# Second block reordered: state space setup earlier, all eight gate panels in one row, attention heads spread over them

### Which function is being tuned?

```python
h = rms_norm_2(x, attn_norm_g[i])
proj = h @ w_in[i] + b_in[i]
q, k, v, u, gate_attn, gate_ssm = jnp.split(proj, SPLIT_POINTS, axis=-1)
...
attn = sliding_window_attention(q, k, v, attn_sinks[i])
y = s5_ssm(u, ssm_a_re[i], ssm_a_im[i], ssm_log_dt[i], ssm_b_re[i], ssm_b_im[i],
           ssm_c_re[i], ssm_c_im[i], ssm_d[i])
y_val, y_gate = jnp.split(jax.nn.gelu(y, approximate=False) @ w_glu[i] + b_glu[i], 2, axis=-1)
ssm = y_val * jax.nn.sigmoid(y_gate)
merged = (jax.nn.sigmoid(gate_attn) * (attn @ w_branch_attn[i])
          + jax.nn.sigmoid(gate_ssm) * (ssm @ w_branch_ssm[i]))
x = x + merged @ w_out[i]
```

### What does the change do?

The setup of the state space model (`ssm_setup`) becomes side work of the first down projection, and its part for the outputs is split off (`ssm_outputs_setup`) and follows the first half's inputs. The four gate panels of the state space branch move ahead of the attention branch's products, directly behind the four gate panels of the attention, and the heads are now stepped once per piece over these eight panels, no longer 10 times per 8 pieces over four. `MIDWAY` goes from 12 to 10. Three of the branch products then stand between the gates and `glu`, the fourth between `glu` and the last products. The `q2` panels become dense. Buffers move to make this possible: the norm's rows, the setup's vectors and scratch, and a copy of the biased v. ScalarE's and VectorE's programs are reordered in the same way (VectorE's is shown).

```diff
@@ -42,7 +42,7 @@
 SLOTS = 4
 AHEAD = 3
 PIECES = 4
-MIDWAY = 12
+MIDWAY = 10
 TWO_PI = 2.0 * np.pi
 
 
@@ -204,43 +204,47 @@
...
-        self.FW = sb("norm_rows", [P, D], R + 88 * K)
+        self.FW = sb("norm_rows", [P, 4, 2 * PANEL], A + 16 * K)
+        self.SV = sb("ssm_vectors", [P, 32, ST], R + 92 * K)
+        self.POW = sb("a_powers", [P, 2, ST, BLK], R + 94 * K)
+        self.BTR = sb("bbT_re", [P, 4, P], R + 96 * K)
+        self.BTI = sb("bbT_im", [P, 4, P], R + 98 * K)
+        self.TMP = sb("setup_scratch", [P, 512], R + 88 * K)
-        self.SCR = sb("ssm_scratch", [P, 1024], R + 63 * K)
-        self.POW = sb("a_powers", [P, 2, ST, BLK], R + 67 * K)
-        self.BTR = sb("bbT_re", [P, 4, P], R + 69 * K)
-        self.BTI = sb("bbT_im", [P, 4, P], R + 71 * K)
-        self.SV = sb("ssm_vectors", [P, 32, ST], R + 77 * K)
-        self.MG = sb("merged", [P, TT, D], R + 79 * K)
         self.GS = sb("ssm_gates", [P, TT, D], R)
+        self.VV = sb("v_biased", [P, TT, KVH2 * DH2], R + 36 * K + 512)
+        self.SCR = sb("ssm_scratch", [P, 1024], H + 26 * K)
+        self.MG = sb("merged", [P, TT, D], H + 34 * K)
...
@@ -275,11 +279,11 @@
         self.kv2 = self.panel(w, KCOL2, 256, whole, "act", "act")
         gate = lambda first, p: self.panel(w, QKVU2 + first + p * PANEL, PANEL, whole, "dve", "dve")
         self.gate_attn = [gate(0, p) for p in range(4)]
-        self.branch_attn = [self.panel(t["w_branch_attn_2"][0], p * PANEL, PANEL, [4, 4], "dve", "dve")
-                            for p in range(4)]
-        self.gate_ssm = [gate(D, p) for p in range(3)]
+        self.gate_ssm = [gate(D, p) for p in range(4)]
+        branch = lambda p: self.panel(t["w_branch_attn_2"][0], p * PANEL, PANEL, [4, 4], "dve", "dve")
+        self.branch_attn = [branch(p) for p in range(3)]
         self.glu = [self.panel(t["w_glu_2"][0], p * SSMW, SSMW, [2, 2], "dve", "dve") for p in range(2)]
-        self.gate_ssm.append(gate(D, 3))
+        self.branch_attn.append(branch(3))
         self.branch_ssm = [self.panel(t["w_branch_ssm_2"][0], p * PANEL, PANEL, [2, 2], "dve", "dve") for p in range(4)]
         self.out2 = self.residual(t["w_out_2"][0], whole)
         up = t["w_up_2"][0]
@@ -495,30 +499,28 @@
 
         self.residual(plan.out1, (m.MH, m.ML), side, rows=False, turn=True)
         self.ffn(plan.ffn1, side, False)
+        side.add(self.ssm_setup())
         self.residual(plan.down1, (m.HH, m.HL), side, rows=True, turn=True)
 
-        side.add(self.ssm_setup())
         self.panel(plan.u2, X, side)
-        side.add(self.ssm_first_half())
+        side.add(self.ssm_first_half(), self.ssm_outputs_setup())
         for pan in plan.q2:
-            self.panel(pan, X, side)
+            self.panel(pan, X, side, dense=True)
         self.panel(plan.kv2, X, side)
         side.add(self.attention2())
-        for pan in plan.gate_attn:
-            self.panel(pan, X, side, dense=True)
+        for pan in plan.gate_attn + plan.gate_ssm:
+            self.panel(pan, X, side)
         side.finish()
         pe.wait_ge(ev.attention[1]["outT_lo"], HEADS2 // 2)
-        for pan in plan.branch_attn:
-            self.panel(pan, (m.OH2, m.OL2), side)
         for p in range(3):
             if p == 2:
                 side.add(self.ssm_end())
-            self.panel(plan.gate_ssm[p], X, side)
+            self.panel(plan.branch_attn[p], (m.OH2, m.OL2), side)
         side.finish()
         for pan in plan.glu:
             self.panel(pan, (m.GEH, m.GEL), side)
         side.add(self.glu_turned())
-        self.panel(plan.gate_ssm[3], X, side)
+        self.panel(plan.branch_attn[3], (m.OH2, m.OL2), side)
         side.finish()
         pe.wait_ge(ev["turned_lo"], self.turns)
         for p, pan in enumerate(plan.branch_ssm):
@@ -859,7 +861,7 @@
         pe.wait_ge(ev["dt_rows"], 1)
         self.tr(self.bank(0)[:, 0:ST], m.SROW[:, :]).then_inc(ev["dt_turned"])
         self.free(0, "dt_ready", 1)
-        for _ in range(7):
+        for _ in range(9):
             yield
         pe.wait_ge(ev["bb_ready"], 2)
         for b, src in enumerate((m.BBR, m.BBI)):
@@ -869,6 +871,10 @@
             inst.then_inc(ev["bb_turned"])
             self.free(b, "bbT", b + 1)
             yield
+
+    def ssm_outputs_setup(self):
+        pe, ev, m = self.pe, self.ev, self.m
+        yield
         pe.wait_ge(ev["loaded_c_proj"], 64)
         for i in range(2):
             ps = self.bank(2 + i)
@@ -1518,34 +1525,34 @@
 
         self.residual(plan.out1, side, rows=False, turn=KD)
         self.ffn(plan.ffn1, side, False)
+        side.add(self.ssm_setup())
         self.residual(plan.down1, side, rows=True, turn=2 * KD)
 
-        side.add(self.ssm_setup())
         self.panel(plan.u2, side)
-        side.add(self.ssm_first_half())
+        side.add(self.ssm_first_half(), self.ssm_outputs_setup())
         for pan in plan.q2:
-            self.panel(pan, side)
+            self.panel(pan, side, dense=True)
         self.panel(plan.kv2, side)
         side.add(self.attention2())
         for p, pan in enumerate(plan.gate_attn):
-            self.panel(pan, side, dense=True)
+            self.panel(pan, side)
             self.add_bias(pan, p, m.MG, p)
+        for p, pan in enumerate(plan.gate_ssm):
+            self.panel(pan, side)
+            self.add_bias(pan, 4 + p, m.GS, p)
         side.finish()
-        for p, pan in enumerate(plan.branch_attn):
-            self.panel(pan, side)
-            self.branch2(pan, p, m.MG)
         for p in range(3):
             if p == 2:
                 side.add(self.ssm_end())
-            self.panel(plan.gate_ssm[p], side)
-            self.add_bias(plan.gate_ssm[p], 4 + p, m.GS, p)
+            self.panel(plan.branch_attn[p], side)
+            self.branch2(plan.branch_attn[p], p, m.MG)
         side.finish()
         for p, pan in enumerate(plan.glu):
             self.panel(pan, side)
             self.glu(pan, p)
         side.add(self.glu_turned())
-        self.panel(plan.gate_ssm[3], side)
-        self.add_bias(plan.gate_ssm[3], 7, m.GS, 3)
+        self.panel(plan.branch_attn[3], side)
+        self.branch2(plan.branch_attn[3], 3, m.MG)
         side.finish()
         for p, pan in enumerate(plan.branch_ssm):
             self.panel(pan, side)
@@ -2010,8 +2017,8 @@
-        sc1 = m.SCR[:, 0:256].rearrange("p (s h) -> p s h", h=GROUP)
-        sc2 = m.SCR[:, 256:512].rearrange("p (s h) -> p s h", h=GROUP)
+        sc1 = m.TMP[:, 0:256].rearrange("p (s h) -> p s h", h=GROUP)
+        sc2 = m.TMP[:, 256:512].rearrange("p (s h) -> p s h", h=GROUP)
...
@@ -2022,13 +2029,13 @@
             inst.then_inc(ev["bb_ready"])
             dve.wait_ge(ev["bb_ready"], 1 if dst is m.BBR else 2)
             yield
-        yield
-        yield
-        step(dve.memset(m.CTR[:, :, :], 0.0))
-        dve.memset(m.CTI[:, :, :], 0.0).then_inc(ev["c_zeroed"])
-        yield
-        yield
         yield from self.ssm_powers(V(ABR), V(ABI))
+
+    def ssm_outputs_setup(self):
+        self.dve.memset(self.m.CTR[:, :, :], 0.0)
+        self.dve.memset(self.m.CTI[:, :, :], 0.0).then_inc(self.ev["c_zeroed"])
+        for _ in range(3):
+            yield
 
     def ssm_powers(self, a_re, a_im):
         dve, m, step = self.dve, self.m, self.step
```

More of the change, by code:

```diff
@@ L206, in on_chip @@
         self.CG = sb("conv_gelu", [P, 2, S], R + 96 * K)
-        self.FW = sb("norm_rows", [P, D], R + 88 * K)
-        self.TOK2 = sb("projected2", [P, TT, QKVU2], R)
[L210 to L222, removed]
-        self.SCR = sb("ssm_scratch", [P, 1024], R + 63 * K)
@@ L224, in on_chip @@
-        self.POW = sb("a_powers", [P, 2, ST, BLK], R + 67 * K)
-        self.BTR = sb("bbT_re", [P, 4, P], R + 69 * K)
-        self.BTI = sb("bbT_im", [P, 4, P], R + 71 * K)
-        self.CTR = sb("cT_re", [P, ST, 2 * GROUP], R + 73 * K)
-        self.CTI = sb("cT_im", [P, ST, 2 * GROUP], R + 75 * K)
-        self.SV = sb("ssm_vectors", [P, 32, ST], R + 77 * K)
-        self.MG = sb("merged", [P, TT, D], R + 79 * K)
-        self.GROW = sb("gate_bias_rows", [P, 2, PANEL], R + 95 * K)
-        self.BRE = sb("b_re", [P, ST, GROUP], R + 14 * K)
@@ L233, in on_chip @@
[L233 to L238, removed]
-        self.GS = sb("ssm_gates", [P, TT, D], R)
-        self.GLU = sb("glu", [P, TT, 2 * SSMW], R + 16 * K)
-        self.GBR = sb("b_glu_rows", [P, 2 * SSMW], R + 24 * K)
@@ L242, in on_chip @@
-        self.SH = sb("ssmT_hi", [P, 4, S], R + 53 * K, F32R)
-        self.SL = sb("ssmT_lo", [P, 4, S], R + 57 * K, F32R)
+        self.FW = sb("norm_rows", [P, 4, 2 * PANEL], A + 16 * K)
[3 more added lines that the diff above has]
+        self.BTI = sb("bbT_im", [P, 4, P], R + 98 * K)
+        self.BRE = sb("b_re", [P, ST, GROUP], A + 8 * K)
+        self.BIM = sb("b_im", [P, ST, GROUP], A + 9 * K)
@@ new lines, in on_chip @@
+        self.BBR = sb("bb_re", [P, ST, 2 * GROUP], A + 10 * K)
+        self.BBI = sb("bb_im", [P, ST, 2 * GROUP], A + 12 * K)
```

(85 more changed lines are left out.)

### What does the profiler show before the change?

One profiled execution on the slowest core, in us unless ns is written; L12 is line 12 of the kernel. 1 busy time (PEld: TensorE's weight loads), 2 busy tenths in 40 slices (PEclk: granted clock), 3 DMA queues, 4 the chain that ended last, 5 costly groups with the idle time before them and its releaser, 6 DMA issues.

```text
span 3011.5 us, 32088 instructions
## 1 busy us (share of the span) xinstructions
PE 2917.8 (97%) x13201; PEld 2388.6 (79%) x13201; DVE 1675.3 (56%) x1935; ACT 1325.6 (44%) x1638; POOL 270.2 (9%) x369
## 2 busy tenths in 40 slices
PE   8999999999999999999999998796999999999998
PEld 6888887888888888888888776575788888888886
DVE  4464645555555545545455567654755666666444
ACT  5444445444445444444354444342544444444443
POOL 0000000000000000000000029595100000000000
PEclk9999999999999999999999999898999999999999
DMA  6555453555555555555555643253555555555563
GB/s 228 195 168 196 148 194 130 187 191 192 189 186 186 191 190 187 190 188 187 203 193 188 189 145 119 88 183 98 191 191 182 183 194 181 183 191 188 184 204 126
DMA packets 277407, 536.72 MB, mean 178 GB/s; under 512 B 17218, under 2 KB 19710, under 8 KB 277006
## 3 DMA queue, kind: packets, MB, share of 16 engines
q1 hardware_dynamic: 266400, 528.52, 53.1%
q10 hardware_dynamic: 10861, 6.17, 0.8%
HBM read 532.55 MB, written 2.10 MB: 178 GB/s over the span
## 4 chain that ended last, share of the span: by engine, by line
PE 88%; POOL 5%; DVE 4%; ACT 2%; issue 1%; DMA 0%; ACTq 0%; DVEq 0%
PE panels L547 28%; PE panels L549 28%; PE panels L548 28%; PE side L565 2%; DVE weights_lo L1582 1%; POOL ssm_states L420 1%; POOL scan_step L412 1%; POOL ssm_states L419 1%; POOL scan_step L415 1%; POOL ssm_states L437 1%; POOL ssm_scratch L435 1%; ACT weights_hi L1077 0%; ACT probabilities L1289 0%; POOL merged L448 0%; DVE probabilities L1857 0%
## 5 line engine op out<-in xcount | busy, mean ns | idle before, releaser
L1582 DVE TENSOR_TENSOR weights_lo<-weights,weights_hi 128x1024 fp32r<-128x1024 f32 (+1 forms) x1032 | 1259.5, 1226 | 1047.2 <-ACT weights_hi L1077 1042.6
L1077 ACT ACTIVATE weights_hi<-weights 128x1024 fp32r<-128x1024 f32 (+1 forms) x1032 | 1064.8, 1035 | 1175.1 <-PE panels L549 1161.8
L547 PE MATMUL panels<-weights_hi,xT_hi 128*128 128x512 f32 (+1 forms) x2752 | 1091.4, 397 | 3.8 <-DVE xT_lo L1630 1.9
L549 PE MATMUL panels<-weights_hi,xT_lo 128*128 128x512 f32 (+1 forms) x2752 | 1076.0, 391 | 0.0
L548 PE MATMUL panels<-weights_lo,xT_hi 128*128 128x512 f32 (+1 forms) x2752 | 1075.2, 391 | 0.0
L547 PEld LDWEIGHTS panels<-weights_hi,xT_hi 128*128 128x128 f32 x2752 | 521.5, 190 | 117.1 <-issue 8.7
L549 PEld LDWEIGHTS panels<-weights_hi,xT_lo 128*128 128x128 f32 x2752 | 521.0, 189 | 109.4
L548 PEld LDWEIGHTS panels<-weights_lo,xT_hi 128*128 128x128 f32 x2752 | 522.2, 190 | 103.1 <-issue 0.2
L547 PE MATMUL panels<-weights_hi,hiddenT_hi 128*128 128x512 f32 x704 | 275.3, 391 | 1.5 <-DVE hiddenT_lo L1786 1.5
L549 PE MATMUL panels<-weights_hi,hiddenT_lo 128*128 128x512 f32 x704 | 274.3, 390 | 0.0
L548 PE MATMUL panels<-weights_lo,hiddenT_hi 128*128 128x512 f32 x704 | 274.2, 390 | 0.0
(11 more groups left out here) (306 smaller groups left out, 2091.4 us busy)
## 6 DMA issues: line engine op xcount, KB each, us to landing
weights<-in_w_in SPq DMA_DIRECT2D x164, 1024.0 KB, 5.0
weights<-in_w_up SPq DMA_DIRECT2D x88, 1024.0 KB, 5.0
weights<-in_w_ffn_gate SPq DMA_DIRECT2D x44, 1024.0 KB, 5.2
weights<-in_w_ffn_up SPq DMA_DIRECT2D x44, 1024.0 KB, 5.2
weights<-in_w_out SPq DMA_DIRECT2D x32, 1024.0 KB, 5.1
weights<-in_w_ffn_down SPq DMA_DIRECT2D x32, 1024.0 KB, 5.1
weights<-in_w_down SPq DMA_DIRECT2D x32, 1024.0 KB, 5.1
weights<-in_w_ffn_down SPq DMA_DIRECT2D x16, 768.0 KB, 4.2
```

What stands on the lines that cost most here:

```text
L547: pe.matmul(acc, a, wh, start=k0 + k == 0, stop=False)
L549: inst = pe.matmul(acc, b, wh, start=False, stop=k0 + k == total - 1)
L1077: self.act.activation(self.m.HI[:, g % PIECES, 0:n], raw, ACT.Copy).then_inc(self.ev["hi_split"])
L1582: self.dve.tensor_tensor(m.LO[:, ring, 0:n], raw, m.HI[:, ring, 0:n].bitcast(F32), ALU.subtract).then_inc(self.ev["lo_split"])
```

### What were the times without the change?

| what | before |
|---|---|
| median of 3 runs | 3012.62 us (3010.48 to 3013.44) |
| profiled execution | 3012.8 us, span 3011.5 us |
| TensorE matmul busy | 2917.8 us, 97% |
| VectorE busy | 1675.3 us, 56% |
| ScalarE busy | 1325.6 us, 44% |
| GpSimd busy | 270.2 us, 9% |
| granted TensorE clock, mean | 0.986 |

### Did it help?

Change in run time: -1.2%.

The kernel after takes 2973.2 us (median of 4 runs, 2972.43 to 2973.53) against 3011.55 us before on the same chip (3008.1 to 3013.44): a ratio of 0.9875, 95% interval 0.9863 to 0.9886, or 38 us less. The profiled execution took 2972.43 us, span 2971.2 us, 40.3 us less than the span before. The same 13201 matmuls are busy for 2900.2 us, 17.6 us less than before, at a mean granted clock of 0.993; the other 22.7 us are time in which TensorE stood still.

What follows compares the result with a forecast made beforehand. TensorE was taken to bound the kernel, with only its stalls and lowered clock between about 1750 and 2090 us to win. Heads 26, setup 4 and scan 8, less 5 us lost, sum to 33 us saved: 2979 us, range 2962 to 2996.

Steps and rivals of the forecast that it cites:

- the bare tail: Heads left over with no panel between them: eight panels offer 64 steps for about 46, saving about 10 us.
- the length of the scan: Second scan's second half: 132 us from the last inputs to TensorE's release, set against 116 us of cover.
- the setup: State space setup leaves the stretch 1750 to 1800 us, where 4.4 us are idle at clock 0.90: 4 us saved.
- Heads covered by panels: Attention heads over eight gate panels, two whole pieces of cover each: 10 us tail, 10 us stalls, 6 us clock.
- the stalls: TensorE's stalls among the heads: 10 us saved, some kept because VectorE is busy 17.18 of 20 us.
- the clock: TensorE's lowered clock among the heads (0.83, and 0.79 in the tail): 6 us saved.
- The place of the inputs: Second scan: second half's inputs end at step 35 of 64, leaving 29 pieces (77 us) of the 116 us cover.
- The wait for the scan: TensorE's wait for the second scan falls from 22.7 to about 15 us, with 116 us covered: 8 us saved.
- Costs: Behind glu the turn has a panel half as long over it, and loads of c follow closer: 5 us lost.
- The way to slower: Late second-half inputs make the scan outlast its cover by over 60 us, VectorE limiting every head: 3025 us; slower 0.04.

### Why was the prediction right or wrong?

The forecast was 33 us saved (2979 us, 2962 to 2996); measured are 38 us (2973.2 us). The direction and the range held. Two of its steps did not, the bare tail and the length of the scan, and a third was much too small, the setup. The total came out near by luck: the terms that belong to the new order were put at 29 us (26 for the heads, 8 for the wait, 5 lost) and the order brought 21; the rest was put at 4 us and brought 18.

**The main cause.** TensorE waits for the second scan before the change and after it (22.7 and 22.1 us), so from the inputs of the scan's second half on, the end is set by a chain: inputs, scan, panels behind the scan. After the change panel work worth one gate panel, 21.3 us, less stands behind the scan (68.0 us from TensorE's release to the last branch product, 91.7 before). That is the largest part of the 40.3 us between the two traces. With nothing changed but this one gate panel put back behind glu, and a branch product of half its size moved ahead, the kernel took 2988.8 us: 15.6 of the 38 us were lost. With the whole order put back it took 2994.6 us. The rest of the gain stands ahead of the scan: the last panel before the gates is finished 14.2 us sooner, and the second half's inputs come another 8.0 us sooner behind it.

**Heads covered by panels, 26 us forecast (10 for the bare tail, 10 for the stalls, 6 for the clock).** As a sum it came near the 21 us that the whole order brings, which hold the other terms too. As a mechanism it failed, in the step "so the uncovered tail goes (about 10 us)". With the tail run bare again, in a kernel that steps its heads ten times per panel, the time was 2970.5 us, with the tail covered 2972.4 us. The tail comes after the inputs of the second half, beside the scan, and what TensorE loses there it would otherwise wait. Covering it pays only through what can be put ahead of the scan's end instead. Stalls ahead of the inputs do count, but ten steps per panel instead of eight cost 8.1 us over the gate panels and brought the wait down by 12.6 us, and the time stayed the same.

**The place of the inputs.** Where the inputs of the second half stand entered the forecast as one of its terms of cover only. `MIDWAY` is the head behind which they come. With `MIDWAY` 12 alone put back the kernel took 2986.9 us, 13.7 us more: the inputs ended 17.5 us later and the wait grew to 34.9 us. The inputs come out only 8.0 us sooner behind kv2's evacuation than before the change: the heads take eight steps per panel and no longer ten, which gives part of the earlier place back.

**The wait for the scan, 8 us of gain forecast, 0.6 measured.** The cover was forecast at 116 us and is 114.7 (136.8 less 22.1). The scan was taken to last 132 us, as before (131.2 from the end of its inputs), and it lasts 136.8. That is the step that failed: GpSimd's time was carried over as a constant. Before the change the first 20 us of the second scan ran beside the bare tail, with VectorE busy for 9.12 us; after it they run beside heads and panels, with VectorE busy for 15.64 us, and GpSimd gets through 22 instructions in them and not 29. Before and then after (windows):

```profile
1944.00:1964.00 20.00, 10.86 (x38) 6.64 (x38) 9.12 (x23) 7.90 (x19) 18.76 (x29) 0.69 0.00 1
```

```profile
1922.00:1942.00 20.00, 20.00 (x92) 14.61 (x91) 15.64 (x27) 8.31 (x19) 19.16 (x22) 1.00 0.37 122
```

Over all eight kernels the scan's length follows the number of weight splits that VectorE does beside it, and not TensorE's wait alone (the scan is counted from the end of its inputs to TensorE's release, and where TensorE doesn't wait, to its own end):

| kernel | inputs end, us | TensorE's wait, us | scan, us | weight splits beside it |
|---|---|---|---|---|
| one gate panel behind `glu` again | 1923.4 | 36.6 | 129.6 | 30 |
| before | 1944.4 | 22.7 | 131.2 | 33 |
| after, order put back | 1925.0 | 24.1 | 132.1 | 33 |
| after, `MIDWAY` 12 | 1939.6 | 34.9 | 133.5 | 34 |
| after | 1922.1 | 22.1 | 136.8 | 38 |
| after, setup put back | 1929.6 | 22.2 | 136.9 | 38 |
| ten steps per panel, tail bare | 1909.7 | 0 | 138.8 | 42 |
| ten steps per panel | 1912.0 | 9.5 | 143.6 | 45 |

A longer scan also leaves room for more splits, so the table by itself doesn't prove which causes which; the two durations of single instructions below point to the splits.

**The setup out of the way, 4 us forecast.** Undersized. From the evacuation of the panel u2 to that of kv2 it is 62.4 us instead of 74.5, 12 us less, and with the order put back the kernel was still 18 us faster than before. The forecast read only the idle time of one window and put it all down to the setup. With the setup alone put back the kernel lost 7 us, and kv2 was finished 3.1 us later; the stretch was 66.1 us, so 8 of its 12 us don't come from the setup's place. What brings them was not varied alone: the dense q2 panels, the memory map and the split-off setup for the outputs came together. The traces point to the first half's inputs, which the dense q2 steps bring out sooner. Before the change they stood under kv2's half-wide panel, where TensorE waited 4.4 us for one of them, and the two intervals in which they could fall took 51.7 us, against 46.1 with the setup put back. The rest of the 7 us is a wait of TensorE for the first scan: it starts at 1734.8 us after the change (1788.6 before), 34 us later with the setup put back, and then TensorE stood about 5 us in front of its outputs.

**Costs, 5 us forecast.** They were put too high. The turn of tiles behind `glu` under a panel half as long cost nothing that shows: behind the scan's release the time over the panels' own is 17.3 us, 19.7 before. The load of c comes close to its use, as said, but TensorE waits only 1.1 us for it.

**The way to slower** (the second inputs so late that the scan outlasts its cover by over 60 us) didn't happen, but it named the right danger: four steps later for these inputs cost 13.7 us.

### What carries over to other kernels?

Where the bottleneck engine waits for a long task of another engine (here TensorE for the scan on GpSimd), follow the chain through that task: what starts it, its length, what stands behind it. Work moved from behind the task to beside it is gained as long as there is a wait to fill. Stalls beside the task are free until the wait is used up, and mending them alone brings nothing; here a bare tail of heads cost nothing that could be measured (2970.5 us with it, 2972.4 without), while one panel behind the scan cost 15.6 us and two heads ahead of its start 13.7 us. Do not carry a GpSimd duration over to a place where VectorE is busier: put a range on it from the fastest and slowest of its instructions.

### What did the runs show of the hardware?

GpSimd's float32 operations between SBUF tiles have two typical durations here. After the change, in the first steps of the second scan (timeline of GpSimd):

```profile
1926.68 0.76 POOL L416 TENSOR_TENSOR scan_step<-ssm_states,ssm_vectors 128x256 f32<-128x256 f32 x1
...
1930.32 1.61 POOL L416 TENSOR_TENSOR scan_step<-ssm_states,ssm_vectors 128x256 f32<-128x256 f32 x1
```

The same operation on the same shape takes 0.76 or 1.61 us, and the large step of 128x900 takes 1.79 or 2.67 us: about 0.87 us more in both, whatever the size. It looks like a wait added to an instruction that is otherwise as quick as ever, not like a slower one. VectorE's operation beside it is the weight split, a subtraction of two SBUF tiles. It takes 1.22 us where it is left alone, and it gets longer too: late in the second scan, after the change, its median is 2.03 us and the longest takes 2.47 us (min, median and max in ns):

```profile
L1589 DVE TENSOR_TENSOR weights_lo<-weights,weights_hi x7: 1226/2031/2466, 2018.9 to 2036.2; 128x1024 fp32r<-128x1024 f32 x7
```

In the kernel with one gate panel behind `glu` again VectorE does nothing from 2020 to 2040 us (first the window, then the large steps of the second scan), and all eight of the large steps that read the powers take the short time; in the kernel with ten steps per gate panel, where the splits run on, their median is 2.67 us:

```profile
2020.00:2040.00 20.00, 0.00 (x0) 0.00 (x0) 0.00 (x0) 0.00 (x0) 18.98 (x20) 0.50 0.00 0
```

```profile
L439 POOL TENSOR_TENSOR ssm_scratch<-a_powers,ssm_states x8: 1791/1792/1792, 2022.1 to 2049.1; 128x900 f32<-128x900 f32 x8
```

```profile
L439 POOL TENSOR_TENSOR ssm_scratch<-a_powers,ssm_states x8: 1792/2674/2682, 2014.0 to 2051.8; 128x900 f32<-128x900 f32 x8
```

The Trainium skill, SBUF — State Buffer, section "Who interferes with whom", says that a VectorE instruction with two SBUF inputs contends with a GpSimd instruction that reads SBUF, and calls the port pair that the two share an exclusive lock. The trace agrees, as far as the 0.87 us more per step, the longer splits and the eight short steps beside an idle VectorE go; no run here varied the split alone.

The second surprise is how that closes a loop: TensorE's wait stops the weight splits, and this shortens the scan. Taking 21 us of cover away cost 15.6 us. In the other direction, starting the scan 10.1 us sooner, with ten steps per gate panel, put more splits beside it and brought its end forward by only 3.3 us.
